# A streaming encoder step on eight cores: sample probabilities as the stationary operand, and a new order of the first third

## The edit

Two parts. In the products of the sample's probabilities with cached values, the probabilities (turned, 32 columns for each head) become the stationary operand and the values the moving one, 128 or 256 columns wide; the result has tokens on the partitions and is transposed back on TensorE (`To`, `Tos`, `Tox`). The prompt's `AV` products swap operands too. The squares of the norm of each head are then sums along a row, taken by ScalarE while it squares (`accum_out`), and the product with ones (`o_sum`) and the broadcast of the diagonal (`rb o`) go. The second part is the first third: other order of loads, splits, `own` and `slot` steps, other slots for the first nine units so that high and low parts no longer lie on the raw weights of their own unit, four buffers for turned keys rather than two, the keys turned one step later rather than two or three, the own tokens' square sums by 16 one-column products on TensorE (`so`) rather than from a second copy in rows, and the turns of the probabilities moved behind the scores of a later head.

```diff
+    def slot_out(u, n):
+        add("slot_out", u, n)
+        later(1, "kt", u, n)
...
     def both_slots(n):
         add("slot", 0, n)
         big("slot", 1, n)
+        if n + 2 <= SLOTS:
+            add("x_slot", n + 2)
         for u in range(2):
             add("slot_out", u, n)
-            later(2, "kt", u, n)
+            later(1, "kt", u, n)
 
     add("setup")
+    add("so")
+    add("sum_own")
     add("x_own")
     add("hi", 0, 0); add("hi", 0, 1)
+    add("diag", "own")
     own(0)
-    add("sum_own")
+    add("rb", "own", 0)
+    add("lo", 0, 0); add("lo", 0, 1)
+    add("x_slot", 1)
     own(1)
-    add("diag", "own")
-    add("x_slot", 1)
-    add("lo", 0, 0); add("lo", 0, 1)
+    add("hi", 1, 0)
+    big("slot", 0, 1)
+    add("hi", 1, 1)
+    add("lo", 1, 0)
     own(2)
-    add("hi", 1, 0); add("hi", 1, 1)
+    add("x_slot", 2)
+    add("lo", 1, 1)
     own(3)
-    add("rb", "own", 0)
     add("x_sum", 1)
-    add("x_slot", 2)
-    own(4)
-    add("lo", 1, 0); add("lo", 1, 1)
+    big("slot", 1, 1)
+    add("x_slot", 3)
+    slot_out(0, 1)
     add("x_sum", 2)
-    own(5)
-    slot(0, 1)
-    add("hi", 2, 0); add("hi", 2, 1)
-    slot(0, 2)
-    add("lo", 2, 0); add("lo", 2, 1)
-    add("x_slot", 3); add("x_sum", 3)
-    slot(1, 1)
+    big("slot", 0, 2)
+    slot_out(1, 1)
+    slot_out(0, 2)
     slot(1, 2)
     add("consts")
-    add("x_slot", 4); add("x_sum", 4)
+    add("x_slot", 4)
+    add("x_sum", 3)
+    both_slots(3)
+    own(4)
+    add("hi", 2, 0); add("hi", 2, 1)
+    own(5)
+    add("lo", 2, 0); add("lo", 2, 1)
+    add("x_sum", 4)
+    both_slots(4)
     slot(U_KVA, 1)
-    both_slots(3)
-    add("x_slot", 5)
-    for n in range(4, SLOTS + 1):
+    add("x_sum", 5)
+    for n in range(5, SLOTS + 1):
         if n < SLOTS:
             add("x_sum", n + 1)
         both_slots(n)
-        if n + 2 <= SLOTS:
-            add("x_slot", n + 2)
...
     for hd in range(NH):
         score_pair(diff_step(hd, 0))
+        if hd == 1:
+            turn(1)
+        elif hd == 2:
+            turn(diff_step(0, 1))
         f()
         add("comb", diff_step(hd, 1))
         if hd == 0:
-            turn(0); turn(1)
+            turn(0)
         elif hd == 1:
             add("AVswa", 0); add("AVswa", 1)
-        if hd:
+        else:
             turn(diff_step(hd - 1, 1))
...
-    add("AVsd", 0)
-    m(2)
-    add("AVsd", 1); add("AVss"); add("o_sq")
-    m(3); add("o_sum")
-    m(4); add("diag", "o")
-    m(5); add("rb", "o", 0); add("rb", "o", 1); add("mix")
+    add("AVs"); add("o_sq")
+    m(2); add("o_var")
+    m(3); add("diag", "o")
+    m(4); add("To")
+    m(5); add("Tos")
     m(6); m(7)
...
-    for n in range(2):
-        add("AVsx", n); add("AVx", n)
+    add("AVsx"); add("AVx", 0); add("Tox"); add("AVx", 1)
...
-FIRST_RAW = [0, 1, 2, 3, 9, 2, 6, 0, 1]
+FIRST_RAW = [9, 6, 2, 9, 6, 2, 3, 9, 6]
+PAIRED = (0, 1, U_VB, U_VB + 1)
...
-        if u < N_IN:
-            after.setdefault(at["own", 2 * u + 1], []).extend((("lo", u, 0), ("lo", u, 1)))
-        else:
-            after.setdefault(long_steps[min(p + 1, max(p, first - 2))], []).append(("lo", u, 0))
-            after.setdefault(long_steps[min(p + 2, max(p, first - 2))], []).append(("lo", u, 1))
+        after.setdefault(long_steps[min(p + 1, max(p, first - 2))], []).append(("lo", u, 0))
+        after.setdefault(long_steps[min(p + 2, max(p, first - 2))], []).append(("lo", u, 1))
...
-        slot_k = over("slot_k", p_at + 12288, [P, 2, UC])
+        slot_k = over("slot_k", p_at + 12288, [P, 4, UC])
...
-                        load_rows(0)
-                        sp.dma_start(x_tail[P - 32:P, :], a["x_tail"]).then_inc(s_rows[SLOTS + 1], 16)
+                        load_slot(1)
                         load_unit(1)
-                        sp.dma_start(table[:, n_gains:], a["table"][:, n_gains:]).then_inc(s_table, 16)
-                        load_slot(1)
-                        load_unit(2)
                         load_slot(2)
+                        sp.dma_start(table[:, TABLE_HEAD:], a["table"][:, TABLE_HEAD:]).then_inc(s_table, 16)
                         load_rows(1)
                         sp.dma_start(slot_rope, a["slot_rope"]).then_inc(s_const, 16)
+                        load_rows(2)
+                        load_slot(3)
                         sp.dma_start(vector, a["vector"].partition_broadcast(P)).then_inc(s_const, 16)
-                        for n in range(3, SLOTS + 1):
+                        load_unit(2)
+                        load_slot(4)
+                        load_rows(3)
+                        load_slot(5)
+                        load_rows(4)
+                    elif kind == "x_sum" and x[1] + 4 <= SLOTS:
+                        n = x[1] + 4
+                        if n > 5:
                             load_slot(n)
-                            load_rows(n - 1)
-                        load_unit(4)
-                        load_unit(6)
-                        load_rows(SLOTS)
-                        sp.dma_start(mask_raw, a["masks"]).then_inc(s_mask, 16)
-                        load_unit(3)
+                        load_rows(n)
+                        if n == SLOTS:
+                            sp.dma_start(mask_raw, a["masks"]).then_inc(s_mask, 16)
+                    elif x == ("x_sum", SLOTS):
+                        load_unit(FIRST_RAW.index(3))
...
+                    if kind == "so":
+                        for col, ts in ((0, slice(0, P)), (1, slice(DECS, OWN))):
+                            for k in range(KD):
+                                once(("squares", k * X_PARTS // KD), s_xsq, k * X_PARTS // KD + 1)
+                                last = mm(out[:, col:col + 1], x_sq[:, k, ts], ones[:, 0:1], col == 0 and k == 0,
+                                          k == KD - 1)
...
-                    elif kind == "AVsd":
-                        pe.wait_ge(*freed(("Tsd",)))
-                        for hd in (2 * x[1], 2 * x[1] + 1):
-                            cs = slice(hd * P, hd * P + P)
-                            for kb in range(4):
-                                mm(out[:, 16 * hd:16 * hd + 16], cv_diff[:, kb, cs],
-                                   t_small[:, 64 * kb + 16 * hd:64 * kb + 16 * hd + 16], kb == 0, False)
-                            last = mm(out[:, 16 * hd:16 * hd + 16], v_new[0:DECS, cs],
-                                      t_small[0:DECS, 256 + 16 * hd:256 + 16 * hd + 16], False, True)
...
+                    elif kind == "AVs":
                         pe.wait_ge(*freed(("Tss",)))
...
+                        for kb in range(4):
+                            for hd in range(NH):
+                                r = slice(32 * hd, 32 * hd + 32)
+                                mm(out[r, 0:P], t_small[:, P * kb + 32 * hd:P * kb + 32 * hd + 32],
+                                   cv_diff[:, kb, hd * P:hd * P + P], kb == 0, False)
                         for hd in range(NH):
-                            mm(out[:, hd:hd + 1], o_sq[:, hd, 0:P], ones[:, 0:1], hd == 0, True)
-                        last = mm(out[0:64, NH:NH + 1], o_sq_new, ones[:, 0:1], False, True)
+                            r = slice(32 * hd, 32 * hd + 32)
+                            mm(out[r, 0:P], t_small[0:DECS, 512 + 32 * hd:512 + 32 * hd + 32],
+                               v_new[0:DECS, hd * P:hd * P + P], False, True)
+                        mm(out[:, P:2 * P], t_small[:, 640:768], cv_swa, False, True)
+                        last = mm(out[:, P:2 * P], t_small[0:DECS, 768:896], va_new[0:DECS, :], False, True)
+                    elif kind == "To":
+                        pe.wait_ge(s_diag, DIAG["diag", "o"] + 1)
+                        for hd in range(NH):
+                            last = turn(out[:, hd * P:hd * P + P], o_rows[:, hd, :])
...
                     elif kind == "AVsx":
                         pe.wait_ge(*freed(("Tsx",)))
-                        for t in range(4 * x[1], 4 * x[1] + 4):
-                            hd = t // 2
-                            for kb in range(2):
-                                last = mm(out[:, 16 * t:16 * t + 16], cv_mem[:, kb, t * P:t * P + P],
-                                          t_small[:, kb * P + 32 * hd + 16:kb * P + 32 * hd + 32], kb == 0, kb == 1)
+                        for kb in range(2):
+                            for hd in range(4):
+                                last = mm(out[32 * hd:32 * hd + 32, 0:256],
+                                          t_small[:, kb * P + 32 * hd:kb * P + 32 * hd + 32],
+                                          cv_mem[:, kb, 256 * hd:256 * hd + 256], kb == 0, kb == 1)
...
                     elif kind == "sum_own":
-                        square_rows(0, x_rows[:, 0, :], sums[:, 0:1])
-                        square_rows(SLOTS + 1, x_tail[P - 32:P, :], sums[P - 32:P, SLOTS + 1:SLOTS + 2])
+                        for n in range(X_PARTS):
```

(117 more changed lines are left out.)

136 lines of the change are left out of this document (52 added, 84 removed).

## What the kernel has to compute

```python
qa, ka, va, qb, kb, vb = project(rmsnorm(hp, g_attn[l]), w_in[l], pos_p)
oa = swa_prompt(qa, ka, va, a_sinks[l])
ob = rmsnorm(diff_prompt(qb, kb, vb, lam), g_subln[l]) * (1.0 - lam_init)
hp = hp + jnp.concatenate([oa, ob], axis=-1) @ w_out[l]
mk, mv = mem_kv(mem_prompt, g_mem[l], w_xkv[l])
hp = hp + cross_attn(rmsnorm(hp, g_cross[l]), mk, mv, w_xq[l], w_xo[l])
hp = hp + sq_relu_mlp(rmsnorm(hp, g_mlp[l]), w_up[l], w_down[l])
# the samples hs: the same, with diff_sample and swa_sample over their caches
# (512 differential keys, 128 window keys, 256 memory keys) and the 16 new rows

def diff_core(q, k, v, mask, lam):
    s = jnp.einsum('bqhcd,bkhcd->bhcqk', q, k).astype(jnp.float32) * (HEAD_DIM ** -0.5)
    p = jax.nn.softmax(jnp.where(mask, s, -jnp.inf), axis=-1)
    a = p[:, :, 0] - lam * p[:, :, 1]
    return jnp.einsum('bhqk,bkhe->bqhe', a.astype(v.dtype), v)
```

## Baseline

| | before |
|---|---|
| time, median of 3 runs | 467.56 us (452.88 to 467.85) |
| the profiled execution: its time | 452.71 us |
| its span on the slowest core | 449.6 us on the page, 450.2 us in the table of cores |
| spans of the eight cores | 443.4 to 450.2 us |
| mean granted TensorE clock of the cores | 0.966 to 0.978 |
| PE busy | 421.5 us (94% of the span) |
| DVE, ACT, POOL busy | 135.9, 126.8, 58.5 us |
| the chain that ended last: PE, DMA, DVE | 80%, 11%, 3% |
| read from HBM | 80.55 MB on this core |

### One profiled run, no edit

One profiled execution on the slowest core, in us unless ns is written; L12 is line 12 of the kernel. 1 busy time (PEld: TensorE's weight loads), 2 busy tenths in 40 slices (PEclk: granted clock), 3 DMA queues, 4 the chain that ended last, 5 costly groups with the idle time before them and its releaser, 6 DMA issues.

```text
span 449.6 us, 8265 instructions; the slowest of 8 cores (443.4 to 450.2 us)
## 1 busy us (share of the span) xinstructions
PE 421.5 (94%) x3063; PEld 392.4 (87%) x3063; DVE 135.9 (30%) x335; ACT 126.8 (28%) x295; POOL 58.5 (13%) x89
## 2 busy tenths in 40 slices
PE   7797988999799999999999999999799999999993
PEld 7797867998466787999999998999799999999993
DVE  1275824226942520651511612111031111001102
ACT  1636432172244441661123402322021111001100
POOL 0005223332000000250312500001000000000000
PEclk9898998999899999986999999999999999999997
DMA  7996734460000227895458643459997777770001
GB/s 198 321 250 234 252 112 187 160 216 0 2 1 1 93 95 280 284 284 189 177 200 276 202 178 108 176 176 298 337 335 282 280 271 273 262 272 36 2 0 52
DMA packets 16374, 82.67 MB, mean 184 GB/s; under 512 B 2896, under 2 KB 4576, under 8 KB 7888
## 3 DMA queue, kind: packets, MB, share of 16 engines
q1 hardware_dynamic: 16336, 82.15, 55.0%
HBM read 80.55 MB, written 1.70 MB: 183 GB/s over the span
## 4 chain that ended last, share of the span: by engine, by line
PE 80%; DMA 11%; DVE 3%; issue 3%; ACT 2%; SPq 0%; DVEq 0%; POOLq 0%; POOL 0%; ACTq 0%
PE banks L816 78%; DMA x_rows<-in_x_rows 4%; DMA out_mem_v<-mv 3%; PE banks L820 2%; DMA w_raw<-in_w 2%; DMA w_raw<-in_w_first 2%; DVE both_lo L1355 1%; ACT both_hi L1111 1%; DVE negmax L1448 1%; DVE x_lo L1364 0%; DVE y L1536 0%; ACT x_rows L1116 0%; SPq L744 0%; POOLq L712 0%; POOL slot_k L1646 0%
## 5 line engine op out<-in xcount | busy, mean ns | idle before, releaser
L816 PE MATMUL banks<-act_a,w_raw 128*128 128x144 f32 x928 | 119.3, 289 | 7.8 <-DVE hidden L1390 3.4
L816 PEld LDWEIGHTS banks<-act_a,w_raw 128*128 128x128 f32 x928 | 116.8, 192 | 9.4 <-issue 8.8
L816 PE MATMUL banks<-hidden,w_raw 128*128 128x144 f32 x512 | 62.9, 286 | 0.0
L816 PEld LDWEIGHTS banks<-hidden,w_raw 128*128 128x128 f32 x512 | 62.8, 190 | 0.0
L816 PE MATMUL banks<-both_hi,x_hi 128*128 128x512 f32 (+1 forms) x128 | 50.0, 391 | 4.6 <-DVE both_lo L1355 2.7
L816 PE MATMUL banks<-both_hi,x_lo 128*128 128x512 f32 (+1 forms) x128 | 48.5, 379 | 0.0
L816 PE MATMUL banks<-both_lo,x_hi 128*128 128x512 f32 (+1 forms) x128 | 48.5, 379 | 0.0
L816 PEld LDWEIGHTS banks<-both_hi,x_hi 128*128 128x128 f32 x128 | 25.6, 200 | 10.3 <-issue 6.5
L816 PE MATMUL banks<-act_b,w_raw 128*128 128x144 f32 x256 | 31.7, 286 | 0.0
L816 PEld LDWEIGHTS banks<-act_b,w_raw 128*128 128x128 f32 x256 | 31.5, 190 | 0.0
L816 PEld LDWEIGHTS banks<-both_hi,x_lo 128*128 128x128 f32 x128 | 25.7, 201 | 4.2
(11 more groups left out here) (211 smaller groups left out, 566.4 us busy)
## 6 DMA issues: line engine op xcount, KB each, us to landing
w_raw<-in_w SPq DMA_DIRECT2D x60, 1024.0 KB, 5.9
x_rows<-in_x_rows SPq DMA_DIRECT2D x8, 512.0 KB, 7.2
x_raw<-in_x_slots SPq DMA_DIRECT2D x7, 512.0 KB, 12.6
w_raw<-in_w_first SPq DMA_DIRECT2D x4, 256.0 KB, 6.9
ck_diff<-in_ck_diff SPq DMA_DIRECT2D x1, 1024.0 KB, 4.8
xm_raw<-in_mem SPq DMA_DIRECT2D x1, 1024.0 KB, 6.0
cv_diff<-in_cv_diff SPq DMA_DIRECT2D x1, 1024.0 KB, 5.7
mem_rows<-in_mem_rows SPq DMA_DIRECT2D x1, 1024.0 KB, 6.0
```

The lines of the kernel that those rows point to most:

```text
L816: return nc.tensor.matmul(out, lhs, rhs, start=start, stop=stop, skip_group_check=True)
```

## Timing with the edit

Faster: a run takes 3.1% less time than it did.

The changed kernel takes 439.94 us (median of 4 runs, 439.64 to 440.51); the kernel before beside it 461.25 us (452.88 to 467.85), and the ratio of the runs that can be compared is 0.9694 (95% interval 0.9652 to 0.9735), 3.1% faster.

A forecast was written before the change was run, and what follows sets the result against it. The prediction took TensorE to bound the kernel, waiting and at half clock in the first third. It summed 9.5 + 2.5 + 2 = 14 us off 452.7 us, 438.7 us, and predicted 439 us, 430 to 451 us in 8 of 10 cases.

The forecast's parts named there:

- The first third: From 9.28 to 90 us: 6 of 10.1 us idle time and 3.5 of 6.9 us lost clock return, 9.5 us.
- the products added and those removed cancel: Row sums and diagonal broadcast removed, transposes and `so` added: these about cancel, with no gain or loss counted.
- The turns and earlier splits: Between 108 and 136 us, PE idles 4.3 us on late low parts and turns; 2.5 us should return.
- The sample's products: From 200 to 215 us, clock 0.70 costs 4.5 us; moving 128 columns keeps the array busier, 2 us counted.
- Later waits unchanged: After the changed stages: nothing depends on the order before, so later waits stay as they were; no gain counted.
- The way to no gain: Three raw-weight slots and tied row loads cause new DMA waits, half clock moves elsewhere: 452 us; within 2% had 0.22.

## Review

### Why the time came out near the prediction, and its sum did not

The main cause of the measured outcome is the new form of the sample's products: with that part alone, at the old order of everything else, the kernel took 439.96 us, against 450.0 to 451.7 us for the kernel before beside it and 439.94 us for the whole change. That is one time, but the spans say the same: where a die's four cores had a mean granted clock of 0.96 or more, the slowest of them spanned 9 to 10 us less than in the kernel before (means of 440.6 against 449.9 us and 437.6 against 447.8 us in two series). The stretch from the sample's products to the output projection shrank from 30.55 to 20.53 us, and cross attention of the sample gave 2.1 us more. The prediction's total (14 us, to 439 us) met the measured 440 us by luck: 12.7 us too much for the first third stood against 10.1 us too little for the sample's products and 2.7 us too little for the turns.

**The first third: 9.5 us forecast, a loss of 3.2 us measured up to the first scores.** The prediction took 6 of 10.1 us of idle time and 3.5 of 6.9 us of half clock for recoverable, since DMA had room. This is the step that failed. After the change the same stretch (9.28 to 90 us, core 1) holds 10.0 us of idle time and 6.8 us of half clock. The wait for weights on DMA went, as foreseen (3.9 us in the mean of the cores), and so did one for a rotation on VectorE (2.4 us); but the wait for the low parts of the first slot grew from 1.9 to 3.8 us, and the wait of the turns for their keys (`slot_k`, made on GpSimd) from 1.1 to 4.3 us.

On top of that PE had more to do. The prediction let the products added and those removed cancel. Up to the first scores PE's records are the same in both kernels but for 32 one-column records for the own tokens' sums, added in front of the first weights: 4.0 us of PE in the mean of the cores, against 3.2 us that the kernel lost up to the first scores. The first product behind them also ran at half clock on core 1 (4.14 us for 16 records). With these sums moved behind the first product it started 4.2 us earlier and the first scores only 0.8 us, because the sums took their 4.0 us there instead; so that run does not tell how much the other engines hold PE up. The wait for the keys, 4.4 us, did not change with the place of the sums. What that wait hangs on is read from the chain of work that ended last, kernel after, core 1, in order of time (start, us, what):

```profile
49.30 0.23 PE banks L840 x2
...
49.61 0.04 ACT kt L1134
...
49.89 1.06 ACT x_hi L1134
...
52.19 0.48 DVE slot_a L1444
52.66 0.52 DVE slot_b L1450 x2
...
54.31 0.71 POOL slot_k L1672
55.16 0.57 PE banks L840 x2
```

ScalarE takes its steps in order: it first copies the turned keys of the slot before, for which PE must have turned them, and only then splits the next slot (`x_hi`); VectorE, GpSimd and then PE's next turn wait in a row. Turning keys one step later instead of two or three shortens the distance that hid this. That reading of the chain was not tried by itself.

**The turns and earlier splits: 2.5 us forecast, 5.2 us measured** between the first differential scores and those of the sample. The mechanism was right and the size too small: PE's idle time in this stretch fell from 4.7 to 0.6 us (mean of the cores); before, 2.7 us of it was a wait for low parts and 1.0 us one for turned probabilities. With the loss before it, the new order as a whole is worth 1.9 us in the traces of the two kernels and 1.0 us where it was run without the sample's part (ratio 0.9919, interval 0.9804 to 1.0035, not told apart from no change).

**The sample's products: 2 us forecast, 12.1 us measured.** The term had the right mechanism and too small a size, and it left two out. It consists of:
- the clock, 4.4 us. The stretch took 30.55 us before and 26.1 us where the clock stayed up with the old form, on two cores of the kernel with the new order alone. With nothing changed but 64 moving columns instead of 16, it took 26.4 us on six cores of eight. The prediction had seen 4.5 us of lost clock in the trace and counted 2, doubting whether stationary blocks of 32 columns would keep the clock up. They did, on every core of every kernel with the new form.
- products side by side, 3.9 us. Left out. With the heads one after another, 8 records took 1.06 us; in the order of the change 32 take 1.08 us. The Trainium skill, "TensorE: Matmul & The Clock Gate", Part 3: Packing small matmuls, says that small matmuls placed in different 32×32 tiles of the array run concurrently. The trace agrees, by a factor of 3.9 with four groups of 32 columns.
- steps removed, 1.7 us, the rest (26.1 less 20.5 less 3.9): the one-column row sums of the heads and the broadcast of the diagonal (1.38 us of PE each), less the transposes added (0.63 and 0.38 us). The prediction said that products removed and added cancel, the own tokens' sums among them; they do not, with 1.7 us gained here and 4.0 us spent in the first third.
- cross attention of the sample, 2.1 us: 32 records of 16 columns, 1.86 us for each half of them, became 16 records in 1.07 us. Left out.

**Later waits unchanged: nearly.** From the last products of cross attention to the end the kernel lost 1.0 us, most of it clock: half clock cost 0.6 us there before and 1.7 us after (mean of the cores), and idle time stood at 5.0 and 5.2 us. On core 1 the wait for `hidden` is still there (3.8 us before, 3.3 us after), and the clock is 0.83 from 300 to 320 us.

**The way to no gain** was that waits on loads only turn into new waits on DMA and the half clock moves elsewhere. In the first third the half clock moved and the waits were replaced, though by waits on VectorE and GpSimd and not on DMA; it did not decide the time because the gain lay elsewhere.

### What to carry to other kernels

Where a product has few moving columns, make it the stationary operand and put independent results into different 32-column groups, turning about among them: here 32 records then took the time of 8. "TensorEngine Tiling (Array Packing)" of the Trainium skill, When to Use Tiling, names that very swap for a moving side of 64 columns or fewer; this trace agrees, with 10.0 us in one stretch, of which 3.9 us come from the groups side by side. Look at the granted clock beside the busy time behind every run of narrow products, as 15 us with PE at 100% busy held 70% of the work of full clock here. Count the products that a change adds at the place where they stand: 32 one-column records cost 4.0 us. And before counting idle time as recoverable, follow what each engine does in order behind the wait that you remove: two waits may sum to the same 10 us in new places, and a total that comes out right does not show that its terms did.

### What the runs showed of the hardware that was not expected

- TensorE fell to half clock, 1.2 GHz, without idling. In the kernel before it was busy for 15.00 of 15.00 us at a mean granted clock of 0.70, behind products with 16 moving columns; with 64 moving columns in as many records it kept 2.4 GHz on six cores of eight. With the same narrow products it kept 2.4 GHz on two cores of eight in another kernel. In all, the clock fell in this stretch on 14 of 16 cores with 16 moving columns, on 2 of 8 with 64, and on none of 40 with the probabilities stationary, so narrowness makes the fall likely and does not settle it. The Trainium skill, "TensorE: Matmul & The Clock Gate", What's actually happening, says that the clock gate is set by how busy the array has been recently. No row here contradicts that, but they show that the busy column of the profile is not the measure of it: it stood at 100% through the fall.
- Eight records with 16 moving columns took 1.06 us, with 64 columns 1.10 us, and with 128 columns and 32 stationary ones, in one column group, 1.06 us: in these products the width of the moving operand cost next to nothing.
- One stretch repeats to 0.02 us over eight cores and over three different kernels (20.52 to 20.55 us), while whole executions of one kernel scatter by 1 to 5 us. For a change in one stage, the stage in the trace says more than the time.
